# h from a second, channel-major copy of x, in chunks of 512 tokens

## The edit

x is handed in twice: as before by token, and once more laid out by channel (`x_by_channel`, chunks of 512 tokens). The tiles by token are now read for their sums of squares alone. For each chunk GpSimd forms four columns of 1/rms; VectorE spreads them on a diagonal; one fp32 matmul with ones turns them into a row of 512 values on all partitions, in a PSUM bank; VectorE then makes hT directly, one eighth of the channels at a time, as xT times gain times that bank. The first three latent groups advance by one matmul each as an eighth of h is made, the other two and sm follow. The transposes and ScalarE's copies of them are gone. The query, key and value groups of chunk 2 join those of chunk 3 in the attention stage. ScalarE evicts the keys of the front and the decay input; banks, buffers and the order of loads are changed with it; the loads of qg and kg wait for the h of chunk 2.

```diff
+    out = [("xs", t) for t in range(4)] + [("sin", 0), ("sin", 1)]
+    for c in range(NC4):
+        q, k, v, x1, x2, sm = ("q", 0, c - 1), ("k", 0, c - 1), ("v", 0, c - 1), ("X1", c - 1), ("X2", c - 1), ("sm", c)
+        first = 0 < c < 3
+        xs = [("xs", t) for t in range(4 * c + 4, 4 * c + 8) if t < NT]
+        out += [("rs", c), ("diag", c), ("rsb", c)]
+        for kc in range(8):
+            out += [("h", c, kc)] + [("F", ("lat", c, j), kc) for j in range(3)]
+            if c == 0 and kc % 2 == 1:
+                out += [("rtr", kc // 2, 0), ("rtr", kc // 2, 1)]
+        if first:
+            out += group(x1) + group(x2) + [("rope", c - 1)]
+        out += [("sq", c, 0), ("sq", c, 1), ("sq", c, 2), ("ones", c, 0), ("ones", c, 1)]
+        for kc in range(8):
+            out += [("F", ("lat", c, j), kc) for j in (3, 4)]
+            if kc == 1:
+                out.append(("ones", c, 2))
+        out += xs[0:1] + [("norm", c, 2), ("nlat", c, 2)] + group(sm) + [("kr", c)]
+        out += xs[1:3]
+        if first:
+            out += group(q) + [("ev", q)]
+        out += [("sq", c, 3), ("sq", c, 4)] + xs[3:4]
+        if first:
+            out += group(k) + [("ev", k)]
+        out += [("ones", c, 3), ("ones", c, 4), ("norm", c, 4), ("nlat", c, 4), ("alr", c)]
+        if first:
+            out += group(v) + [("ev", v)]
     return out
...
-N_QKG = (6, 7, 7, 12)
+N_QKG = (5, 7, 8, 12)
...
                 if p == 0:
-                    groups += [("X1", 3), ("X2", 3), ("q", 0, 3), ("k", 0, 3), ("v", 0, 3)]
+                    for c in range(2, NC4):
+                        groups += [("X1", c), ("X2", c), ("q", 0, c), ("k", 0, c), ("v", 0, c)]
...
+    diag = at(o_kg + 8192, F32, 512)
+    rep = [at(o_qg, F32, S), at(o_qg + 8192, F32, S)]
+    xs = [at(off, F32, D) for off in (o_kg, o_kg + 4096, o_Q + 8192, o_Q + 12288, o_K + 8192, o_K + 12288)]
+    xT = [r3(A.at(32768 + 2 * 8192, F32, 4096), 8), r3(at(o_qg, F32, 4096), 8)]
...
         def load_x(t):
-            engine.dma_start(out=xs[t % NXB], in_=x_d[t * 128:(t + 1) * 128, :]).then_inc(d_xs[t % NXB], 16)
+            if t >= NXS:
+                e.wait_ge(a_xss, t - NXS + 1)
+            engine.dma_start(out=xs[t % NXS], in_=x_d[t * 128:(t + 1) * 128, :]).then_inc(d_xs[t % NXS], 16)
+
+        def load_xT(c):
+            if c >= 2:
+                e.wait_ge(*drained(("rsb", c - 2)))
+            elif c == 1:
+                for idx in range(2):
+                    e.wait_ge(*full(("rtr", 3, idx)))
+            for k in range(4):
+                engine.dma_start(out=xT[c % 2][:, 2 * k:2 * k + 2, :], in_=r3(xT_d[c * 128:(c + 1) * 128, k * 1024:(k + 1) * 1024], 2)).then_inc(d_xT[c % 2][k], 16)
...
+        for t in range(4):
             load_x(t)
...
+        load_xT(0)
+        for c in range(1, NC4):
+            for t in range(4 * c, 4 * c + 4):
+                load_x(t)
+            load_xT(c)
...
+            if st[0] == "rs":
+                c = st[1]
+                ss, ms, rs = (st0[:, NT * k + 4 * c:NT * k + 4 * c + 4] for k in range(3))
+                e.wait_ge(a_xss, 4 * c + 4)
                 engine.tensor_scalar(out=ms, in0=ss, scalar1=1.0 / D, scalar2=EPS, op0=ALU.mult, op1=ALU.add).then_inc(g_xms, 1)
+                e.wait_ge(g_xms, c + 1)
+                TT(out=rs, in0=ms, in1=mhalf[:, 0:1].to_broadcast([128, 4]), op=ALU.pow).then_inc(g_xrs, 1)
+                if c == 0:
+                    engine.dma_start(out=wuq, in_=r3(wuq_d, 3)).then_inc(d_wuq, 16)
+                    engine.dma_start(out=wukv, in_=r3(wukv_d, 2)).then_inc(d_wukv, 16)
+
+        e.wait_ge(*drained(("rsb", 2)))
+        load_slot("qg")
+        load_slot("kg")
...
-            elif st[0] == "xt":
-                t = st[1]
-                e.wait_ge(v_xn, t + 1)
+            elif st[0] == "rsb":
+                e.wait_ge(g_const, 24)
+                e.wait_ge(v_diag, st[1] + 1)
                 b = bank_free(st)
-                for kc in range(8):
-                    mm = engine.transpose(out=bank_b(b)[:, kc * 128:(kc + 1) * 128], in_=xn[t % 2][:, kc * 128:(kc + 1) * 128], identity=ident_b)
-                last_of(st, mm)
+                last_of(st, engine.matmul(bank(b), lhsT=ones_f, rhs=diag, start=True, stop=True))
...
-            elif st[0] == "xc":
-                t = st[1]
-                b = filled(("xt", t))
-                engine.activation(out=hT[:, :, t * 128:(t + 1) * 128], in_=r3(bank_b(b), 8), func=AF.Copy).then_inc(B.drained[b], 1)
...
-                STT(out=xn[t % 2], in0=xs[t % NXB], scalar=rs, in1=gin_bc, op0=ALU.mult, op1=ALU.mult).then_inc(v_xn, 1)
+            elif st[0] == "diag":
+                c = st[1]
+                e.wait_ge(g_xrs, c + 1)
+                if c >= 2:
+                    e.wait_ge(v_qr, 2 * c - 2)
+                elif c == 1:
+                    filled(("rsb", 0))
+                rs = st0[:, 2 * NT + 4 * c:2 * NT + 4 * c + 4]
+                TT(out=r3(diag, 4), in0=ident_f.unsqueeze(1).to_broadcast([128, 4, 128]), in1=rs.unsqueeze(2).to_broadcast([128, 4, 128]), op=ALU.mult).then_inc(v_diag, 1)
+            elif st[0] == "h":
+                _, c, kc = st
+                e.wait_ge(d_small, 48)
+                e.wait_ge(d_xT[c % 2][kc // 2], 16 * (c // 2 + 1))
+                b = filled(("rsb", c))
+                op = STT(out=hT[:, kc, c * 512:(c + 1) * 512], in0=xT[c % 2][:, kc, :], scalar=gin_t[:, kc:kc + 1], in1=bank(b), op0=ALU.mult, op1=ALU.mult)
+                op.then_inc(v_h if kc < 7 else B.drained[b], 1)
```

More of the change, by code:

```diff
@@ L22 @@
 NXB = 4
+NXS = 6
 NPT = 3
@@ L45, in at, with tile @@
         return self.views[dtype][:, off // sz: off // sz + n]
[L47 removed]
+    def tile(self, dtype, n):
+        align = 64 if n * DSZ[dtype] >= 64 else 16
         off = (self.top + align - 1) // align * align
@@ L236, in build_program @@
     x_d = din("x", [S, D])
+    xT_d = din("x_by_channel", [NC4 * 128, 8 * 512])
     pos_d = din("pos", [128, NT], I32)
-    gin_d = din("g_in", [1, D])
+    gin_d = din("g_in", [128, 8])
     wcq_d = din("w_cq", [128, 3 * 1024])
@@ L282, in build_program @@
     sign_t = A.tile(F32, 1)
+    ones_f = A.tile(F32, 128)
+    gin_t = A.tile(F32, 8)
     gq_t = A.tile(F32, 3)
@@ L379, in build_program @@
     n_misc = 0
+    IN_FRONT = [st[1] for st in FRONT if st[0] == "F" and st[2] == 0]
     for st in FRONT + ATTN:
[L381 to L385, removed]
+        if st[0] == "rtr":
+            B.take(st, (1, 5, 6, 7)[(2 * st[1] + st[2]) % 4])
+        elif st[0] == "rsb":
+            B.take(st, 0)
         elif st[0] == "ones" and st[2] in (0, 3):
-            B.take(("norm",) + (st[1], (2, 4)[st[2] // 3]), n_misc % 2)
-            n_misc += 1
+            B.take(("norm",) + (st[1], (2, 4)[st[2] // 3]), st[2] // 3)
         elif st[0] == "F" and st[2] == 0:
-            if st[1][0] == "lat":
-                B.take(st[1], 3 + st[1][2])
+            key = st[1]
+            if key[0] == "lat":
+                B.take(key, (2, 3, 4, 6, 7)[key[2]])
+            elif key[0] == "sm":
+                B.take(key, 5, drains=2)
+            elif key in IN_FRONT:
+                B.take(key, {"X1": 5, "X2": 1, "q": 1, "k": 0, "v": 5}[key[0]])
             else:
-                B.take(st[1], n_misc % 2)
+                B.take(key, n_misc % 2)
                 n_misc += 1
@@ L462, in build_program @@
     g_const, v_const, g_vones, g_gcon = sem("g_const"), sem("v_const"), sem("g_vones"), sem("g_gcon")
-    d_xs = [sem(f"d_xs{i}") for i in range(NXB)]
-    d_gin, d_pos, d_small = sem("d_gin"), sem("d_pos"), sem("d_small")
-    a_xss, g_xms, g_xrs, v_xn = sem("a_xss"), sem("g_xms"), sem("g_xrs"), sem("v_xn")
+    d_xs = [sem(f"d_xs{i}") for i in range(NXS)]
+    d_xT = [[sem(f"d_xT{i}_{k}") for k in range(4)] for i in range(2)]
+    d_pos, d_small = sem("d_pos"), sem("d_small")
+    a_xss, g_xms, g_xrs, v_diag, v_h = sem("a_xss"), sem("g_xms"), sem("g_xrs"), sem("v_diag"), sem("v_h")
     v_ang, a_sin = sem("v_ang"), sem("a_sin")
@@ L495, in drained, with read_once @@
         return B.drained[b], after
+    def read_once(key):
+        b, _, before, _ = B.of[key]
+        return B.drained[b], before + 1
     LAST_O = [("O", 30), ("O", 31)]
@@ L504, in load_x @@
         def load_x(t):
-            engine.dma_start(out=xs[t % NXB], in_=x_d[t * 128:(t + 1) * 128, :]).then_inc(d_xs[t % NXB], 16)
+            if t >= NXS:
[9 more added lines that the diff above has]
+                engine.dma_start(out=xT[c % 2][:, 2 * k:2 * k + 2, :], in_=r3(xT_d[c * 128:(c + 1) * 128, k * 1024:(k + 1) * 1024], 2)).then_inc(d_xT[c % 2][k], 16)
         engine.dma_start(out=posi, in_=pos_d).then_inc(d_pos, 16)
-        load_x(0)
-        engine.dma_start(out=gin_bc, in_=gin_d.to_broadcast([128, D])).then_inc(d_gin, 16)
-        for t in range(1, NXB):
+        for t in range(4):
             load_x(t)
+        engine.dma_start(out=gin_t, in_=gin_d).then_inc(d_small, 16)
```

(114 more changed lines are left out.)

45 lines of the change are left out of this document (11 added, 34 removed).

## What the kernel has to compute

```python
def rmsnorm(x, g):
    xf = x.astype(jnp.float32)
    y = xf * lax.rsqrt(jnp.mean(xf * xf, axis=-1, keepdims=True) + EPS)
    return (y * g.astype(jnp.float32)).astype(x.dtype)

h = rmsnorm(x, g_in[l])
proj = h @ w_in[l]                      # (B, 2048, 6320)
(c_q, c_kv, k_r, z_mla, q_g, k_g, v_g, a_lr, z_gla,
 gate_mla, gate_gla) = jnp.split(proj, split_points, axis=-1)
q  = (rmsnorm(c_q, g_q[l]) @ w_uq[l])   # c_q 384 wide, 8 heads of 64+32
kv = (rmsnorm(c_kv, g_kv[l]) @ w_ukv[l])# c_kv 256 wide, 8 heads of 64+64
# rope on the last 32 of q and on k_r, causal softmax attention, * silu(z_mla), @ w_proj_mla
# GLA over q_g, k_g, v_g with decay from a_lr, rmsnorm, * silu(z_gla), @ w_proj_gla
merged = sigmoid(gate_mla) * y_mla + sigmoid(gate_gla) * y_gla
x = x + merged @ w_out[l]
return rmsnorm(x, g_final)
```

## Where the time went without the edit

| what | value |
|---|---|
| median of 3 executions | 790.96 us (787.63 to 790.98) |
| profiled execution | 789.55 us, span of its slowest core 788.0 us |
| spans of the 8 cores | 780.6 to 788.0 us |
| TensorE busy | 725.7 us, 92% of the span |
| VectorE, ScalarE, GpSimd busy | 400.6, 438.5, 81.6 us |
| TensorE busy in 20:40, 40:60, 60:80, 80:100, 100:120 us | 16.12, 15.52, 15.82, 15.61, 15.76 us |
| granted TensorE clock in those stretches | 1.00, 0.83, 1.00, 1.00, 1.00 |
| share of the DMA engines there | 1.00, 0.35, 0.52, 0.47, 0.23 |
| latent matmuls (L711) in 16:30 and in 30:45 us | 0 and 45 |
| first score matmul (L809) | 110.7 us |
| VectorE product from PSUM, 128x512 f32 (L1369) | 687 ns |
| blocks of weights arena<-w_blocks | 16, 1024 KB each, 10.8 us to landing |

### Its profile

One profiled execution on the slowest core, in us unless ns is written; L12 is line 12 of the kernel. 1 busy time (PEld: TensorE's weight loads), 2 busy tenths in 40 slices (PEclk: granted clock), 3 DMA queues, 4 the chain that ended last, 5 costly groups with the idle time before them and its releaser, 6 DMA issues.

```text
span 788.0 us, 12472 instructions; the slowest of 8 cores (780.6 to 788.0 us)
## 1 busy us (share of the span) xinstructions
PE 725.7 (92%) x3888; PEld 353.4 (45%) x3888; DVE 400.6 (51%) x651; ACT 438.5 (56%) x788; POOL 81.6 (10%) x156
## 2 busy tenths in 40 slices
PE   1877879999999999999999999879999999999996
PEld 1533334544454444433336666434444444444442
DVE  5586666545345322266657888632222333333676
ACT  4567548888888788666667777422222111111544
POOL 3212010000000000000002333333000410000000
PEclk9989999999999999999999999989999999999998
DMA  8934517000000000410060000497020200000596
GB/s 194 229 92 115 87 20 127 1 15 1 1 15 1 1 1 1 84 25 1 1 107 2 2 2 2 89 236 131 0 54 1 54 0 1 1 1 1 192 311 246
DMA packets 12847, 48.10 MB, mean 61 GB/s; under 512 B 2528, under 2 KB 3040, under 8 KB 10736
## 3 DMA queue, kind: packets, MB, share of 16 engines
q0 software_dynamic: 3312, 19.47, 14.7%
q1 hardware_dynamic: 9472, 27.84, 11.5%
HBM read 56.80 MB, written 8.39 MB: 83 GB/s over the span
## 4 chain that ended last, share of the span: by engine, by line
PE 78%; DVE 6%; issue 6%; ACT 5%; DMA 3%; POOL 1%; SPq 1%; DVEq 0%; ACTq 0%; POOLq 0%
PE psum L926 14%; PE psum L855 8%; PE psum L921 7%; PE psum L839 7%; PE psum L809 6%; PE psum L936 6%; PE psum L827 6%; PE psum L748 6%; PE psum L915 4%; PE psum L711 3%; PE psum L846 2%; DMA arena<-x 2%; ACT arena L1020 1%; DVE arena L1236 1%; ACT arena L1035 1%
## 5 line engine op out<-in xcount | busy, mean ns | idle before, releaser
L1020 ACT ACTIVATE arena<-psum 128x1024 bf16<-128x1024 f32 (+1 forms) x160 | 145.5, 934 | 32.6 <-PE psum L809 17.1
L1110 ACT ACTIVATE arena<-psum 128x512 f32<-128x512 f32 x64 | 38.2, 597 | 162.4 <-PE psum L926 162.4
L926 PE MATMUL psum<-arena 128*128 128x512 bf16 x512 | 122.0, 381 | 0.0
L809 PE MATMUL psum<-arena 96*128 96x512 bf16 (+1 forms) x320 | 89.1, 347 | 5.0 <-ACT arena L1020 4.5
L855 PE MATMUL psum<-arena 128*128 128x512 bf16 x384 | 89.0, 379 | 1.3 <-ACT arena L1076 1.3
L827 PE MATMUL psum<-arena 128*128 128x512 bf16 (+1 forms) x320 | 84.7, 346 | 3.6 <-DVE arena L1281 3.3
L926 PEld LDWEIGHTS psum<-arena 128*128 128x128 bf16 x512 | 50.4, 98 | 61.5 <-issue 2.0
L748 PE MATMUL psum<-arena 128*128 128x512 bf16 x256 | 74.0, 378 | 0.4 <-DVE arena L1209 0.4
L921 PE MATMUL psum<-arena 128*128 128x512 bf16 x256 | 60.5, 379 | 0.0
L839 PE MATMUL psum<-arena 128*128 128x512 bf16 x256 | 58.2, 380 | 0.0
L1371 DVE SCALAR_TENSOR_TENSOR arena<-arena,psum 128x512 bf16<-128x512 f32 x32 | 22.0, 687 | 69.7 <-ACT arena L1110 69.7
(11 more groups left out here) (148 smaller groups left out, 1088.2 us busy)
## 6 DMA issues: line engine op xcount, KB each, us to landing
arena<-x SPq DMA_DIRECT2D x32, 512.0 KB, 5.9
arena<-w_blocks POOLq DMA_DIRECT2D x16, 1024.0 KB, 10.8
out<-arena SPq DMA_DIRECT2D x15, 512.0 KB, 3.9
arena<-w_cq POOLq DMA_DIRECT2D x3, 256.0 KB, 13.4
arena<-arena SPq DMA_DIRECT2D x12, 64.0 KB, 2.3
arena<-w_uq POOLq DMA_DIRECT2D x1, 576.0 KB, 10.6
arena<-g_in SPq DMA_DIRECT2D x1, 512.0 KB, 7.2
arena<-w_ckv POOLq DMA_DIRECT2D x1, 512.0 KB, 10.5
```

What stands on the lines that cost most here:

```text
L809: mm = engine.matmul(bank(b + m)[:, n0:512], lhsT=Kall[0:96, i, kt * 128:(kt + 1) * 128], rhs=Qall[0:96, i, c * 512 + n0:(c + 1) * 512], s ...
L926: mm = engine.matmul(bank(b), lhsT=wg[:, kc, cols], rhs=hT[:, kc, sl], start=(kc == 0), stop=(kc == 7))
L1020: engine.activation(out=PT[u % NPT][:, :, n0:512], in_=bank2(b)[:, :, n0:512], func=AF.Exp, scale=SCALE).then_inc(B.drained[b], 1)
L1110: engine.activation(out=yt[n % 2], in_=bank(b), func=AF.Tanh, scale=0.5).then_inc(B.drained[b], 1)
```

## Forecast, written ahead of the run

Before attention nothing was saturated for long and TensorE waited on a chain; from 120 us TensorE was about full. Attention 12 us sooner, less 3.5 us moved into it, left about 8 us: 782 us, range 773 to 791.

## On the chip

New time over old: 1.0445, so slower.

The change made the kernel slower: 824.37 us in the median against 789.3 us before, a ratio of 1.0445 (95% interval 1.0407 to 1.0482), about 35 us. The spans of the profiled cores are 812.5 to 824.1 us (780.6 to 788.0 before). Some executions are longer because the cores of a die show a lower clock (883.87 us once in the changed kernel): the ratios leave these out, the medians hold them, which raises a median by at most 1.3 us, and where they were two of four (the kernel called e7) the table gives the other two times in its place.

What follows compares the result with a forecast made beforehand.

Steps and rivals of the forecast that it cites:

- With 14 us of waits (19 before): TensorE, from 20 us to attention's start: waiting falls to 14 us from 19 before.
- near 99 us: Attention's start: forecast near 99 us, 12 us sooner than the 110.7 us before.
- about 60 us: TensorE's work from 20 us to attention: about 71.5 us, less 11.8, plus 3.5, less 3.5, gives about 60.
- estimate of 0.9 us for a row: TensorE, front stage: four fp32 matmuls for the row of 1/rms, about 0.9 us each, 3.5 us added.
- Latents run from about 25 us: Front stage: x and xT load in 14.7 us, weights in 10 us, so latent matmuls start about 25 us.
- contention of both copies of x with the attention's blocks, 797 us: Loads fill the DMA engines for 90 us; attention starts near 113 us, kernel 797 us; any slowdown was given 0.13.
- The 3.5 us moved come back there: Attention stage: chunk 2's query, key and value groups, moved in, cost 3.5 us, leaving about 8 us gained.
- DVE keeps its load: VectorE, front stage: 32 products by channel at 0.687 us (22 us) replace 20.5 us of rows.

Runs made afterwards that it cites:

- e7: Only chunk 2's query, key and value groups moved back from attention into the front stage, against the changed kernel; 821.48 and 816.92 us, ratio to before 1.0394.

## Looking back

### Why the prediction was wrong

It said 782 us, a gain of 8; the kernel took 824.37 us. It named the right stage and the right engine, and had the sign wrong.

- **The main cause.** About half of the loss is the order that came with the change, in which TensorE starves and runs slowly in the front stage. Two reorderings with the same instructions win back 18.1 of the 35 us (806.27 us): making the next chunk's row of 1/rms and its h ahead of the second latent norm instead of behind it (814.99 us alone), and taking the sine transposes out from between the products of chunk 0's h (814.35 us alone).
- **"With 14 us of waits (19 before)".** This term failed. It was never worked out, it was the old waits less a guess, and the sum does not close with it either: 60 us of work and 14 us of waits from 20 us on end at 94 us, and "near 99 us" is what the old 19 us of waits give. Waiting from 20 us to the first score matmul rose from 17.8 to 34.1 us. The old kernel made h in 16 tiles whose transposes and copies lay between the matmuls of the chunk before. The new one makes a chunk's h in one block at the end of a serial chain (squares, ones matmul, Ln, Exp, norm on VectorE, diagonal, row, first product), so that from row to row a chunk takes 27.4 us; with the block moved ahead of the norm it took 24.0 and 22.4 us, where the old kernel's chunks were 22.5 and 20.1 us apart. The order was in the diff, and following it engine by engine for one chunk would have shown it.
- **TensorE's work, "about 60 us".** It was 79.4 us busy, more than the 72.9 us of the kernel before, though the transposes were gone. The same 192 matmuls of the latents and the small projection took 56.0 us in place of 46.5, and the rows of 1/rms 8.2 us in place of the 3.5 assumed. The granted clock in that stretch was 0.79 against 0.96. Behind a gap the next 24 latent matmuls took 8.12 us; with filler work ahead of them 5.34 us, and the row 0.87 us in place of 2.06. So the estimate of 0.9 us for a row was right at full clock, and the sum took for granted a clock that the new waits took away: about 4 us in that chunk. TensorE was mostly at the lower of its two levels, 1.2 GHz, after each gap (a granted clock of 0.63 in 90 to 99 us), and at 2.4 GHz for the last 20 of these matmuls of the chunk (1.00 in 99 to 106.5 us). The Trainium skill, "TensorE: Matmul & The Clock Gate", section "HAM oscillation — how this bites in real kernels", describes a loop whose work between two waits is shorter than the wait, so that each piece of work starts at the lower clock. The trace agrees in how the work behind a wait starts, but here the work between two waits, about 16 us, is the longer part.
- **"Latents run from about 25 us".** They did (24.8 us), but on the first quarter of the channel-major load alone; its four pieces landed 25.7 us after their issue in the median, beside 2.69 MB of weights and small tables where 1.57 were counted. And it bought nothing: chunk 0 took until 44.5 us for its first 24 latent matmuls, as sine transposes, copies and products waited for each other in turn, and chunk 1's latents began at 63.5 us where the old kernel had 53.6. With the sine transposes first the kernel took 814.35 us.
- **The rival told, contention of both copies of x with the attention's blocks, 797 us.** It was not the cause: it had the DMA engines full for 90 us, and their share was 0.48 in 80 to 100 us. With the second copy read for two chunks only, 4.2 MB less, the kernel took 824.42 us. What did matter in the queues was small: the copy of the key's rotary part took 10.4 us beside the value blocks (3.8 us before), and holding those back gave 821.73 us.
- **"The 3.5 us moved come back there"** (the query, key and value groups of chunk 2, moved into attention). The size was off, the idea right: the stretch of the scores lengthened by 13.7 us with them, 5.2 of them busy, and fell to the old 216 us without them. Put back beside both reorderings they made the front stage longer by 9.6 us, and the kernel took 805.53 us, against 806.27: no gain either way. Put back alone the kernel took 821.48 and 816.92 us.
- **"DVE keeps its load"** held: 21.7 us for the products, at 743 ns rather than 687.

What stays open is the other half. With both reorderings the kernel is still 17 us behind the old one. The traces place all of it ahead of the first score matmul (126.4 against 110.7 us, with chunk 2's groups back in front), as 6.2 us of busy time at a lower clock and 9.5 us of waiting. The load of chunk 0's second copy is not much of it, since chunk 1's latents begin at 54.1 us, as in the old kernel (53.6). The chunks from there to chunk 3's first latent lose 5.3 us, and the last stretch 9.9 us (24.4 against 14.5). No run told apart what of that is the last chunk's lack of a next chunk's work to lie beside it, what the remaining serial steps, and what ScalarE's new work, the copies of the keys, for which TensorE waits 3.2 us before two of the rows.

### What to carry to other kernels

Here 11.8 us of TensorE's work were removed and the stage became 22.8 us longer, in good part because what stayed no longer lay beside other work. So before a fine-grained producer (16 tiles between the matmuls of the chunk before) is made into a few large blocks, write down for one block what each engine does while the chain runs through the others. In a shared order list, place the next block's input ahead of the current block's last reduction, and don't put a transpose, its copy and a product on the same two engines in turn. And price matmuls behind a gap at the low clock until the trace shows that the gap is gone.

### What the runs showed of the hardware that was not expected

The same load lands at different times on different cores. DMA moved at full share on all of them, but the first product of chunk 0's h, which waits for the first quarter of its channel-major x, starts at 23.25 us on core 0 and at 26.12 us on core 6, in the same execution of the changed kernel; over all eight cores it is 23.03 to 27.07 us:

```profile
23.25 1.41 DVE L1281 SCALAR_TENSOR_TENSOR arena<-arena,psum 128x512 bf16<-128x512 f32 x2 [3.68 <-DMA arena<-x_by_channel]
```

```profile
26.12 1.41 DVE L1281 SCALAR_TENSOR_TENSOR arena<-arena,psum 128x512 bf16<-128x512 f32 x2 [6.32 <-DMA arena<-x_by_channel]
```

The second quarter held up core 6 once more (its second pair of products starts at 33.34 us) and core 0 not at all (29.28 us). The first score matmul followed on these two at 135.1 and 127.7 us; over all eight cores it spread from 125.9 to 135.1 us (108.0 to 111.6 us in the kernel before). That the late load makes those cores late is read from the traces, and was not tried by a run. The time of the kernel is that of its slowest core, so a first chunk that waits for 2.1 MB more than before is exposed to this spread.

The kernel with sixteen filler matmuls ahead of the rows shows the other thing: raising the granted clock by added matmuls (mean of a core 0.977 to 0.983 against 0.960 to 0.975) left the time at 824.37 us, since it was paid for with as much delay; that a filler in another place would do the same is not shown.
